# Work of later projections moved from the RWKV recurrence into the levels of a triangular inversion

**Profile.** How to read it: one execution, slowest core, us unless ns; L and a number is a source line. 1 busy time by engine, 2 the same in 40 slices (tenths; PEclk the granted TensorE clock), 3 DMA queues, 4 the chain that set the end, 5 groups by cost and what they waited for, 6 DMA issues and landing times.

```text
span 857.5 us, 15120 instructions; the slowest of 8 cores (851.5 to 857.5 us)
## 1 busy us (share of the span) xinstructions
PE 727.0 (85%) x6814; PEld 449.2 (52%) x6814; DVE 255.1 (30%) x364; ACT 166.3 (19%) x271; POOL 49.3 (6%) x46
## 2 busy tenths in 40 slices
PE   4998989999999999999999999976667666666666
PEld 3888989689965655654455695422222122122111
DVE  3759678974323231113810441100000000000000
ACT  4373472021321211111200112200000000000000
POOL 0435412000000000000000000000000000000000
PEclk9999999999999999999999999999999999999998
DMA  8944636996587977999999999999999999999995
GB/s 276 332 161 141 196 114 198 289 337 208 196 237 224 324 264 269 316 339 340 335 331 335 337 340 333 332 335 337 338 335 343 341 332 334 340 340 331 331 340 184
DMA packets 34928, 250.07 MB, mean 292 GB/s; under 512 B 3952, under 2 KB 4080, under 8 KB 5040
## 3 DMA queue, kind: packets, MB, share of 16 engines
q1 hardware_dynamic: 34272, 246.14, 86.2%
q0 software_dynamic: 448, 2.88, 1.0%
q10 hardware_dynamic: 144, 0.08, 0.0%
HBM read 248.83 MB, written 0.26 MB: 290 GB/s over the span
## 4 chain that ended last, share of the span: by engine, by line
PE 51%; DMA 40%; DVE 5%; ACT 1%; issue 1%; POOL 0%; SPq 0%; DVEq 0%; ACTq 0%
DMA ring<-in_panels 17%; PE st L467 16%; DMA MTT<-in_panels 8%; DMA vecs<-in_panels 8%; PE mb L496 7%; PE st L439 5%; PE st L570 4%; DMA ring<-in_out_panels 4%; DMA vT<-in_out_panels 4%; PE st L805 3%; PE st L528 2%; PE st L530 2%; PE st L529 2%; PE st L450 1%; DVE wlo L1216 1%
## 5 line engine op out<-in xcount | busy, mean ns | idle before, releaser
L467 PE MATMUL st<-ring,vecs 128*64 128x512 f32 x320 | 78.1, 612 | 30.4 <-DMA ring<-in_panels 29.8
L528 PE MATMUL st<-xhi,whi 128*128 128x256 f32 x256 | 75.7, 296 | 7.9 <-DVE wlo L1216 5.7
L1541 DVE TENSOR_TENSOR chain<-st,vecs 128x256 f32<-128x256 f32 x11 | 4.7, 425 | 244.7 <-ACT vecs L1162 244.7
L529 PE MATMUL st<-xlo,whi 128*128 128x256 f32 x256 | 73.8, 288 | 0.0
L530 PE MATMUL st<-xhi,wlo 128*128 128x256 f32 x256 | 73.8, 288 | 0.0
L467 PE MATMUL st<-ring,hn 128*64 128x512 f32 x272 | 66.6, 605 | 1.1 <-DVE MTT L1348 1.1
L439 PE MATMUL st<-hn,ring 128*128 128x256 f32 (+1 forms) x288 | 52.8, 345 | 11.6 <-DMA ring<-in_panels 11.6
L467 PEld LDWEIGHTS st<-ring,vecs 128*64 128x64 f32 x320 | 21.2, 139 | 76.8 <-issue 40.5
L876 ACT ACTIVATE by_tokens<-st,rs 128x512 f32<-128x512 f32 x23 | 15.8, 687 | 210.5 <-PE st L467 210.5
L439 PEld LDWEIGHTS st<-hn,ring 128*128 128x128 f32 x288 | 46.1, 197 | 18.8 <-DMA ring<-in_panels 12.5
L528 PEld LDWEIGHTS st<-xhi,whi 128*128 128x128 f32 x256 | 50.4, 197 | 9.9 <-DVE wlo L1216 6.4
(11 more groups left out here) (328 smaller groups left out, 955.2 us busy)
## 6 DMA issues: line engine op xcount, KB each, us to landing
ring<-in_panels SPq DMA_DIRECT2D x131, 1024.0 KB, 16.3
vecs<-in_panels SPq DMA_DIRECT2D x26, 1024.0 KB, 31.8
MTT<-in_panels SPq DMA_DIRECT2D x15, 1024.0 KB, 32.2
kT<-in_panels SPq DMA_DIRECT2D x11, 1024.0 KB, 31.7
vT<-in_panels SPq DMA_DIRECT2D x11, 1024.0 KB, 28.3
hn<-in_panels SPq DMA_DIRECT2D x10, 1024.0 KB, 33.2
ring<-in_out_panels SPq DMA_DIRECT2D x8, 1024.0 KB, 34.3
gates<-in_panels SPq DMA_DIRECT2D x6, 1024.0 KB, 34.8
```

The source lines that it names most:

```text
L467: last = mm(b[halves[k % 2], :], tokens(k), w[:, k % KW * NC:(k % KW + 1) * NC], start=k < 2, stop=k >= kd - 2)
L528: mm(dst, w_hi, xhi[:, k, :], start=k == 0, stop=False)
L529: mm(dst, w_hi, xlo[:, k, :], start=False, stop=False)
```

**Timings so far.**

| | before |
|---|---|
| median of 3 runs | 852.58 us (851.99 to 852.73) |
| the profiled execution | 859.6 us; span of its slowest core 857.5 us |
| TensorE matmul busy | 727.0 us (85%) |
| weight loads, VectorE, ScalarE busy | 449.2, 255.1 and 166.3 us |
| DMA moved | 250.07 MB, mean 292 GB/s |
| chain of waits, by engine | PE 51%, DMA 40%, DVE 5% |
| panels issued from 300 to 400 us into ring slots, median from issue to landing | 13.9 us |

**Task.**

```
proj = rms_norm(x) @ w_in                 # q, k, v, the RWKV inputs, and the gates (2 x 2048)
o_att  = window_attention(q, k, v) @ w_att_o
y      = wkv7_scan(r, decay, k, v, a, b)  # per head: state = state*w + (state a) b' + v k'
o_rwkv = norm_and_gate(y) @ w_rwkv_o
h = x + (sig(g_att) * o_att + sig(g_rwkv) * o_rwkv) @ w_mix_out
h = h + cross_attention(rms_norm(h), rms_norm(mem))
h = h + swiglu(rms_norm(h))               # hidden width 5632
```

**Change tried.** The products z1 and z3 of every level get one fill each, 10 more in all. In the recurrence w0 gets none in place of two, and s0, s1, s2, u1 and y get two in place of three, 7 fewer in all; yT gets three in place of six. The sum of fills up to yT stays at 119. FILLED, the points at which ScalarE evicts, and the panels at which buffers join the ring are worked out from the same table and move with it.

```diff
 for _l in range(1, LEVELS):
-    FILLS |= {f"{n}_{_l}": 1 for n in ("x0", "x1", "x2", "x3", "z0", "z2")}
+    FILLS |= {f"{n}_{_l}": 1 for n in ("x0", "x1", "x2", "x3", "z0", "z1", "z2", "z3")}
 FILLS |= {"x0_2": 3, "x0_3": 3, "x0_5": 3}
 for _c in range(NCH):
-    FILLS |= {f"w{_c}": 2, f"u{_c}": 2, (f"s{_c}" if _c < NCH - 1 else "y"): 3}
-FILLS |= {"mak3": 1, "u1": 3, "yT": 6}
+    FILLS |= {f"w{_c}": 2, f"u{_c}": 2, (f"s{_c}" if _c < NCH - 1 else "y"): 2}
+FILLS |= {"w0": 0, "mak3": 1, "yT": 3}
```

**After the run.** The kernel now needs 0.71% less time.

The change makes the kernel faster: 846.13 us (844.83 to 846.60, 4 runs) against 852.29 us (851.19 to 852.73, 4 runs) for the kernel before on the same chip, a ratio of 0.9929 with a 95% interval of 0.9915 to 0.9944. That is 6.2 us; the prediction said 4.3 us. Executions in which the cores of one die show a lower granted clock and take longer (893.8 us at 0.90 to 0.93 in one of the kernel before) are left out of all times.

A forecast was written before the change was run, and what follows sets the result against it. The weight stream, full from 340 us, was taken to bound the end: 1.7 panels gained, 5.4 us, less about 1 us for the later join, net 4.3 us, gave 848.3 us, range 845.5 to 852.2.

The forecast's parts named there:

- The mechanism: Levels: ten more fills use five more panels before the weight stream, which sets the end, is full from 340 us.
- the 8.2 us from 310 to 340 us: Weight stream, 310 to 340 us: share 0.68, 0.78 and 0.72, so 8.2 us unused and there to be won.
- the levels' growth: Levels: ten fills at 1.01 us end them 10.1 us later, 3.3 panels of stream time, leaving 1.7 panels, 5.4 us.
- The later join: Start of the recurrence: two buffers join the ring some 7 us later, costing about 1 us.
- TensorE waits 31 us for a panel: After the recurrence: TensorE runs out of panels at 437.6 us and waits 31 us for one.
- TensorE time from 340 to 430 us is worth nothing by itself: Around 340 to 430 us: TensorE time saved or lost doesn't move the end, which is the weight stream.
- The recurrence: Recurrence: 7 fills fewer, about 7 us, so it ends some 3 us later.
- Two fills cover each copy: Recurrence: two fills, 2.0 us, should still cover each copy.
- The wait at yT: At yT: three fills don't cover VectorE, done 4.6 us after y; about 1.6 us of idle TensorE, free.
- The rival, that the stream runs dry in the recurrence: Recurrence: panels used every 4.1 us, 13.9 us backlog runs dry, levels' gain and 2 us lost: 855 us; chance of slower 0.07.

The follow-up runs named there:

- two kernels with the old levels: Kernel before with only the change's fewer recurrence and yT fills, 851.7 and 852.3 us; kernel before with ten more recurrence fills and yT one, 851.54 us.
- the recurrence's part alone: Against the kernel before, levels kept and only the recurrence and yT given the change's fewer fills: 851.7 and 852.3 us.

**Why the prediction was right, and where it was wrong.**

**The mechanism: right.** The prediction said that the end is set by the weight stream, which is full from 340 us on, and that what counts is how much it has moved by then; ten more fills in the inversion levels use five more panels there and free their slots sooner. The main cause of the 6.2 us is just this: by 350 us the stream of a core has moved 2.25 MB more than in two kernels with the old levels, 6.6 us of transfer at 341 GB/s. With only five of the ten fills (and the recurrence's s, u1 and y as before) 3.1 us are won. With the ten fills in other places of the same levels 7.6 us are won. With the recurrence's part alone nothing is won. The place was seen too narrowly: of the 2.2 MB, 1.6 were won from 300 to 320 us and 0.5 from 240 to 270 us, and before the change 18 us of transfer were unused from 240 to 350 us in the mean of the cores, not only the 8.2 us from 310 to 340 us that the prediction counted.

**The size: the term that failed is the levels' growth.** The prediction let the levels end 10.1 us later, ten fills at 1.01 us, and so valued the five panels at 1.7. The levels grew by 8.4 us in the mean of the cores (w0's own fills and turn, 2.4 us, taken out of the time before), which leaves 5 less 2.7, or 2.3 panels, 7.1 us. The rest of the difference is idle time that vanished: before, TensorE stood still in the levels' products without a cause that the profile names, 1.8 to 4.2 us on seven of the eight cores and 2.4 us in the mean; after, on no core. Had these rows been read on all cores (they stand among the waits of TensorE before), the sum would have been 5 less 2.5 panels, 7.8 us, less the 1 us for the join: 6.8 us, where 6.2 were measured. Against the kernel with only the recurrence's part, whose levels are those of before, the growth is 9.0 us, which makes 2.1 panels or 6.5 us. The runs don't part the fills from the vanished idle time: with five of the ten fills it was gone too. Counted by its length, the idle time is worth 2.4 of the 6.2 us.

**The later join: a term that no run shows.** One us was taken off because two buffers join the ring some 7 us later. With these two joined as soon as they were free the kernel took 846.10 us, as without; the 0.4 MB won by 350 us were missing from 350 to 400 us. TensorE also idled 1.1 us a core there, for no cause that the profile names, so that the run doesn't show the term to be nothing.

**"TensorE waits 31 us for a panel": wrong, and it mattered.** The piece of 31.12 us in the chain is the time from a load's issue to its landing, most of it spent behind the loads ahead of it in the queue, since a panel alone takes 3.1 us. TensorE was busy all through 430 to 450 us of the kernel before, as its row of busy time, matmuls first, shows:

```profile
430.00:440.00 10.00, 10.00 (x61) 4.63 (x60) 0.00 (x0) 0.60 (x1) 0.00 (x0) 1.00 0.99 333
440.00:450.00 10.00, 10.00 (x62) 6.95 (x62) 0.98 (x2) 0.60 (x1) 0.00 (x0) 1.00 1.00 329
```

It has true waits for panels only later, none over 2.2 us on this core. From the misreading came the claim that TensorE time from 340 to 430 us is worth nothing by itself. With the levels' ten fills added and the recurrence left full, so that no fill was left to cover VectorE's work behind y, TensorE idled 7.6 us there, its clock fell, the DMA share fell to 0.73 to 0.88 from 400 to 410 us, and the kernel took 851.7 us: all gain gone. With the old levels the same idle time cost nothing (851.5 us). So the second part of the change, which takes 7 fills out of the recurrence, gives nothing by itself, yet it is needed: it keeps 8 fills for yT and what follows, which lets the levels' gain survive. Here the forecast had luck, for by its own reading the recurrence could have been left full.

**The recurrence: right in kind.** Two fills cover each copy: apart from the wait at the start of w0, which both kernels have, no copy or update of the recurrence is waited for. y was forecast 3 us later and was 0.8 us later in the mean of the cores (384.05 against 383.24 us), mostly since the levels' 10.1 us were 8.4. The wait at yT was forecast at 1.6 us, was 1.6 us, and was free: loads issued from 380 to 450 us then still had a median of 20.1 us to their landing.

**The rival, that the stream runs dry in the recurrence:** it didn't; the DMA share stayed at 0.99 to 1.00 from 350 to 400 us on all cores. The margin was not wide: when the two late buffers were joined earlier, the share from 380 to 390 us fell to 0.75 on one core and below 0.92 on six.

**What to carry to other kernels.**

Where a queue of loads is full to the end, work that frees its buffers is to be done before it fills up, and the gain can be estimated ahead in panels: panels used more, less the time that this takes over the time of one panel. Take the time from rows of all cores, idle stretches included. Then follow it to where the engine catches up with the queue, because the same idle time of the engine cost nothing with the stream behind and a whole gain with the stream ahead; when fillers are moved, see what is left to cover the last serial steps. And in a chain of waits a long transfer is issue to landing: look at the engine's own waits before calling it one.

**What the runs showed of the hardware.**

Idle time of TensorE "by issue" in the levels stands at one place of its instruction stream, counted in blocks of 256. This holds on all eight cores of before; for three of them, here is each such stretch of over 0.15 us in the products of the levels, with its end, the position of the instruction behind it among TensorE's weight loads and matmuls, and the time since the last instruction load of 16,384 bytes had ended:

```
core  at us   idle ns  position mod 256   us since the instruction load ended
3     260.3   1157     187                1.3
3     282.0    718     187                1.4
3     303.9   1626     187                1.3
5     258.2   1374     187                1.3
5     279.4    156     187                1.4
5     294.0    253     187                1.5
5     302.4   2449     187                1.5
7     260.3    608     187                1.4
7     282.6   1252     187                1.5
7     297.2    254     187                1.3
7     304.0    804     187                1.0
```

This reads as TensorE waiting for its next block of 256 instructions, at the edges of blocks, where products stand back to back (64 matmuls in 2.0 us). After the change no core has such a stretch in the products. A fill has 4 matmuls per us, a product 30, and with ten more fills the shortest block of the levels took 6.7 us where it took 5.7 before, idle time left out. That isn't the whole reason: with five of the ten fills, and with the ten at x1 and x3, the shortest blocks took 5.7 and 5.8 us, and of the idle time only 0.6 us or less was left on a core. That the load was late because of the weight stream was not tried either. The Trainium skill, page "Runtime: NRT & Kernel Launch", section "Instruction fetch mechanics", says that instructions come in 16 KiB blocks of 256 (this trace agrees: 54 loads, 0.88 MB, and the positions above) and that the fetch is hidden by the pace of issue; here it isn't, with 0.5 to 4.2 us on a core, and the measurement decides.

The clock: after two idle stretches of 3.8 us with a short product between them, the granted clock from 400 to 410 us was 0.54 to 0.86 on the sixteen cores of two runs, part of the stretch at the lower of its two levels, 1.2 of 2.4 GHz. The change's single stretch of 1.6 us left it at 1.00. The Trainium skill, page "TensorE: Matmul & The Clock Gate", section "Part 1: The HAM clock gate (the "warmup" mystery)", describes a gate with just these two levels that follows how busy the array was; the durations agree, 3.68 us for eight matmuls against 1.87.
